# Layer norms with their running sums in PSUM, squares on ScalarE, and the last down pieces ordered by output halves

**Profiler page.** How to read it: one execution, slowest core, us unless ns; L and a number is a source line. 1 busy time by engine, 2 the same in 40 slices (tenths; PEclk the granted TensorE clock), 3 DMA queues, 4 the chain that set the end, 5 groups by cost and what they waited for, 6 DMA issues and landing times.

```text
span 1082.5 us, 15639 instructions
## 1 busy us (share of the span) xinstructions
PE 1049.4 (97%) x6164; PEld 805.5 (74%) x6164; DVE 662.6 (61%) x912; ACT 535.1 (49%) x814; POOL 90.1 (8%) x101
## 2 busy tenths in 40 slices
PE   8998999999899999999999999999999999999995
PEld 7976888888799788886657886557887557887562
DVE  6878645545668789982039884119975109986104
ACT  5674534444357657771047772128764108765102
POOL 0002000000100039930000000000000000000002
PEclk9998999999999999999999999999999999999997
DMA  9933655454262419998999999999999999999991
GB/s 381 405 110 140 252 180 200 184 194 176 99 232 103 159 61 381 371 377 352 421 421 421 421 421 376 423 420 420 422 420 376 422 420 421 421 420 377 420 417 46
DMA packets 48012, 343.28 MB, mean 317 GB/s; under 512 B 5360, under 2 KB 5488, under 8 KB 6592
## 3 DMA queue, kind: packets, MB, share of 16 engines
q1 hardware_dynamic: 46656, 336.09, 76.8%
q0 software_dynamic: 992, 5.56, 1.5%
q10 hardware_dynamic: 288, 0.59, 0.1%
HBM read 341.17 MB, written 1.05 MB: 316 GB/s over the span
## 4 chain that ended last, share of the span: by engine, by line
PE 86%; DVE 7%; ACT 4%; issue 1%; DMA 1%; DVEq 0%; ACTq 0%
PE bank L816 14%; PE bank L566 13%; PE bank L568 12%; PE bank L567 12%; PE bank L807 6%; PE bank L718 6%; PE bank L721 6%; PE bank L724 6%; PE bank L793 3%; DVE wlo L1599 2%; PE bank L560 1%; PE bank L739 1%; PE bank L880 1%; PE bank L798 1%; ACT whi L971 1%
## 5 line engine op out<-in xcount | busy, mean ns | idle before, releaser
L1599 DVE TENSOR_TENSOR wlo<-raw,whi 128x1024 fp32r<-128x1024 f32 x260 | 306.4, 1231 | 18.8 <-ACT whi L1152 17.7
L1152 ACT ACTIVATE whi<-raw 128x1024 fp32r<-128x1024 f32 x260 | 255.9, 1052 | 2.4 <-PE bank L568 2.4
L568 PE MATMUL bank<-whi,al 128*128 128x512 f32 (+1 forms) x624 | 234.6, 376 | 0.0
L816 PE MATMUL bank<-raw,xg 128*64 128x256 f32 x1408 | 161.6, 380 | 0.0
L1277 DVE TENSOR_TENSOR wlo<-raw,whi 128x1024 fp32r<-128x1024 f32 x110 | 130.4, 1221 | 27.2 <-ACT whi L971 26.4
L1651 DVE TENSOR_TENSOR he<-he,bank 128x128 f32<-128x128 f32 x44 | 12.7, 288 | 219.2 <-ACT he L1207 219.2
L566 PE MATMUL bank<-whi,xgh 128*128 128x512 f32 x352 | 142.5, 405 | 3.3 <-DVE wlo L1599 2.9
L567 PE MATMUL bank<-wlo,xgh 128*128 128x512 f32 x352 | 137.1, 389 | 0.0
L568 PEld LDWEIGHTS bank<-whi,al 128*128 128x128 f32 x624 | 118.2, 189 | 22.1
L816 PEld LDWEIGHTS bank<-raw,xg 128*64 128x64 f32 x1408 | 98.5, 137 | 46.0 <-issue 2.2
L971 ACT ACTIVATE whi<-raw 128x1024 fp32r<-128x1024 f32 x114 | 115.3, 1057 | 23.1 <-PE bank L568 17.4
(11 more groups left out here) (283 smaller groups left out, 1360.2 us busy)
## 6 DMA issues: line engine op xcount, KB each, us to landing
raw<-W SPq DMA_DIRECT2D x319, 1024.0 KB, 11.4
scr<-gb_d POOLq DMA_DIRECT2D x3, 1024.0 KB, 5.0
scr<-wbd_d POOLq DMA_DIRECT2D x2, 512.0 KB, 6.2
x<-gb_d POOLq DMA_DIRECT2D x1, 1024.0 KB, 9.3
out_d<-acc SPq DMA_DIRECT2D x4, 256.0 KB, 2.0
x<-x_d SPq DMA_DIRECT2D x1, 512.0 KB, 4.2
x<-x_d ACTq DMA_DIRECT2D x1, 512.0 KB, 7.8
rtab<-rt_d POOLq DMA_DIRECT2D x1, 228.0 KB, 2.8
```

Of the source, the lines that this page charges most:

```text
L568: return nc.tensor.matmul(out, sl, mh, start=False, stop=last, skip_group_check=True)
L816: last = nc.tensor.matmul(bank[n * NARROW:(n + 1) * NARROW, c % 2, 0:FC].rearrange("p (a n) -> p a n", a=2), xg[:, kk, :], gu[:, :, n * P: ...
L1152: nc.scalar.activation(whi[:, q % SPLIT, h * HW:(h + 1) * HW], raw[:, i % RING, h * HW:(h + 1) * HW], ACT.Copy).then_inc(hi_rdy, 1)
L1599: V.tensor_tensor(wlo[:, q % SPLIT, h * HW:(h + 1) * HW], raw[:, i % RING, h * HW:(h + 1) * HW], whi[:, q % SPLIT, h * HW:(h + 1) * HW].bi ...
```

**Starting point.**

- median of the runs: 1084.34 us
- profiled execution, its span: 1084.33 us, 1082.5 us
- busy share PE, DVE, ACT, POOL: 97%, 61%, 49%, 8%
- residual (L1310), both halves of a tile: 1.28 us
- `bn_stats` (L1320), both halves: 1.28 us
- aggregate and epsilon (L1323, L1324): 0.21 and 0.15 us
- scaling passes (L1331, L1340), both halves: 1.40 and 1.42 us
- copy of a 128x512 bank by ScalarE (L982): 0.60 us
- dense norm, tile 0: residual starts, first half of `x` is read by TensorE: 283.27, 288.42 us

**Reference program.**

```python
def layer_norm(x, g, b):
    xf = x.astype(F32)
    mu = jnp.mean(xf, axis=-1, keepdims=True)
    var = jnp.mean(jnp.square(xf - mu), axis=-1, keepdims=True)
    return ((xf - mu) * lax.rsqrt(var + LN_EPS) * g.astype(F32) + b.astype(F32)).astype(x.dtype)
...
    for l in range(DEPTH):
        mix = hybrid_mixer(x, ...)
        x = layer_norm(DEEPNORM_ALPHA * x + mix, ln1_g[l], ln1_b[l])
        ffn = swiglu(x, ...) if l % 2 == 0 else moe_swiglu(x, ...)
        x = layer_norm(DEEPNORM_ALPHA * x + ffn, ln2_g[l], ln2_b[l])
```

**Change tried.** In the three norms the residual is written back into its PSUM bank, and its accumulator gives the sum of each half; VectorE makes the negative mean of them. ScalarE squares the two halves from PSUM with the mean as bias and sums them; VectorE's first scaling pass writes to banks 6 and 7, and ScalarE's second half waits until VectorE has read that bank. The root takes scale and bias from the two sums. The last two down pieces are multiplied one output half (512 columns of one token tile) after the other, each half but the last signals when it is complete, and both slots are freed by the last half. Warming matmuls write to other banks. The last norm of the kernel keeps its form under new names (`last_stats`, `last_scale`).

```diff
@@ PE, mixer: the last two pieces of the output projection @@
                 for t in range(NT):
-                    for j in range(2, 4):
-                        pe.wait_ge(yl_rdy, 4 * l + j + 1)
-                        down(p0 + 7 + j, heads(j), False, j == 3, t)
+                    for n in range(2):
+                        for j in range(2, 4):
+                            pe.wait_ge(yl_rdy, 4 * l + j + 1)
+                            down_half(p0 + 7 + j, heads(j), j == 3, t, n, t == NT - 1 and n == 1, j == 3)
+
+            def down_half(p, act_t, last_piece, t, n, frees, signals):
+
+                for k in range(2):
+                    piece(p, k)
+                    sh, sl = act_t(t, k)
+                    at = slice(k * HW + n * 512, k * HW + (n + 1) * 512)
+                    last = three(bank[:, 2 + 2 * t + n, :], sh, sl, whi[:, p % SPLIT, at], wlo[:, p % SPLIT, at],
+                                 False, last_piece and k == 1)
+                    if frees:
+                        last.then_inc(used, 1)
+                if signals and not frees:
+                    last.then_inc(y_ps, 1)
@@ down @@
                     if t == NT - 1:
                         last.then_inc(used, 1)
-                if last_piece and t == 0:
-                    last.then_inc(y0_ps, 1)
@@ PE, dense @@
-                keep_warm(WARM["mixer"], 6)
+                keep_warm(WARM["mixer"], 0)
...
-                for i, (kind, c) in enumerate(FFORDER):
+                for i, (kind, c) in enumerate(FFORDER[:T_MID]):
                     if i < 2:
...
                     for t in range(NT):
@@ -781,10 +799,31 @@
                             if kind == "A":
                                 pe.wait_ge(h_rdy, NT * (c - 1) + t + 1)
                             gate_up_tile(i, "AB".index(kind), t)
-                        if i == T_MID and t == 0:
-                            turn_h(NCH - 1)
                     if i in T_AFTER:
                         turn_h(T_AFTER[i])
+
+                p = MIXP + T_MID
+                (h0, l0), (h1, l1) = hbuf
+
+                def even(t, k):
+                    return h0[:, t, k * P:(k + 1) * P], l0[:, t, k * P:(k + 1) * P]
+
+                def odd(t, k):
+                    return h1[:, t, k * P:(k + 1) * P], l1[:, t, k * P:(k + 1) * P]
+
+                pe.wait_ge(hTl_rdy, NCH - 1)
+                for k in range(2):
+                    piece(p, k)
+                    downmm(p % SPLIT, k, odd(0, k), False, False, 0)
+                    if k == 0:
+                        turn_h(NCH - 1)
+                down_half(p, odd, False, 1, 0, False, False)
+                pe.wait_ge(hTl_rdy, NCH)
+                down_half(p + 1, even, True, 0, 0, False, True)
+                down_half(p + 1, even, True, 0, 1, False, True)
+                down_half(p + 1, even, True, 1, 0, False, True)
+                down_half(p, odd, False, 1, 1, True, False)
+                down_half(p + 1, even, True, 1, 1, True, True)
@@ PE, router @@
             def router():
-                keep_warm(WARM["last_mixer"], 6)
+                keep_warm(WARM["last_mixer"], 0)
                 transpose_x(3, 0)
-                keep_warm(WARM["tile"], 6, htl[:, :, :].rearrange("p t n -> p (t n)"))
+                keep_warm(WARM["tile"], 3, htl[:, :, :].rearrange("p t n -> p (t n)"))
@@ ScalarE, std @@
                 if ph % 2:
                     nc.scalar.activation(junk[:, ph:ph + 1], ident[:, 0:1], ACT.Sqrt)
                 for t in range(NT):
-                    act.wait_ge(var_rdy, NT * ph + t + 1)
-                    nc.scalar.activation(rstd[:, t:t + 1], mv[:, t, 1:2], ACT.Sqrt).then_inc(std_rdy, 1)
+                    act.wait_ge(mean_rdy, NT * ph + t + 1)
+                    for n in (1, 0):
+                        if n == 0:
+                            act.wait_ge(z_rdy, NT * ph + t + 1)
+                        nc.scalar.activation(sq[:, n], bank[:, 2 + 2 * t + n, :], ACT.Square, bias=mv[:, t, 0:1],
+                                             accum_out=ss[:, t, n:n + 1]).then_inc(ss_rdy, 1)
+                    act.wait_ge(ss_rdy, 2 * (NT * ph + t + 1))
+                    act.wait_ge(ve_rdy, NT * ph + t + 1)
+                    nc.scalar.activation(rstd[:, t:t + 1], ss[:, t, 0:1], ACT.Sqrt, bias=ss[:, t, 2:3],
+                                         scale=1.0 / D).then_inc(std_rdy, 1)
                     if split:
                         split_x(ph + 1, t)
...
@@ VectorE, norm @@
 
             def norm(ph, last_piece):
 
-                src, g2 = (acc, gbx) if ph == 3 else (x, gb)
-
-                def residual(t):
-                    if t == 0:
-                        dve.wait_ge(y0_ps, ph + 1)
-                    else:
-                        dve.wait_ge(used, 2 * last_piece)
-                    marks = []
+                def start(t):
                     for n in range(2):
-                        sl = x[:, t, n * 512:(n + 1) * 512]
-                        V.scalar_tensor_tensor(sl, sl, ALPHA, bank[:, 2 + 2 * t + n, :], ALU.mult,
-                                               ALU.add).then_inc(chain.sem, 1)
-                        chain.k += 1
-                        marks.append(chain.base + chain.k)
-                    return marks
-
-                def stats(t, marks):
-                    for n in range(2):
-                        if marks:
-                            dve.wait_ge(chain.sem, marks[n])
-                        V.bn_stats(bnst[:, t, n, :], src[:, t, n * 512:(n + 1) * 512]).then_inc(chain.sem, 1)
-                        chain.k += 1
-                    dve.wait_ge(chain.sem, chain.base + chain.k)
-                    link(V.bn_aggr(mv[:, t, :], bnst[:, t].rearrange("p a b -> p (a b)")))
-                    V.tensor_scalar_add(mv[:, t, 1:2], mv[:, t, 1:2], EPS).then_inc(var_rdy, 1)
+                        if t == 1 and n == 1:
+                            dve.wait_ge(used, 2 * last_piece)
+                        else:
+                            dve.wait_ge(y_ps, 3 * ph + 2 * t + n + 1)
+                        y = bank[:, 2 + 2 * t + n, :]
+                        chain.mark(V.scalar_tensor_tensor(y, x[:, t, n * 512:(n + 1) * 512], ALPHA, y, ALU.mult, ALU.add,
+                                                          accum_out=bnst[:, t, n, 0:1]))
+                    chain.settle()
+                    V.tensor_scalar(mv[:, t, 0:1], bnst[:, t, 0, 0:1], bnst[:, t, 1, 0:1], -1.0 / D, ALU.add,
+                                    ALU.mult).then_inc(mean_rdy, 1)
 
                 def scale(t):
                     dve.wait_ge(gb_in, 16 * (ph + 1))
-                    marks = []
+                    dve.wait_ge(mean_rdy, NT * ph + t + 1)
+                    zb = 6
                     for n in range(2):
-                        sl = src[:, t, n * 512:(n + 1) * 512]
-                        V.scalar_tensor_tensor(sl, sl, mv[:, t, 0:1], g2[:, 0, n * 512:(n + 1) * 512],
-                                               ALU.subtract, ALU.mult).then_inc(chain.sem, 1)
-                        chain.k += 1
-                        marks.append(chain.base + chain.k)
+                        ins = V.scalar_tensor_tensor(bank[:, zb + n, :], bank[:, 2 + 2 * t + n, :], mv[:, t, 0:1],
+                                                     gb[:, 0, n * 512:(n + 1) * 512], ALU.add, ALU.mult)
+                        if n == 0:
+                            ins.then_inc(z_rdy, 1)
+                            dve.wait_ge(ss_rdy, 2 * (NT * ph + t) + 1)
+                            V.tensor_scalar(ss[:, t, 2:3], ss[:, t, 1:2], 1.0 / D, EPS, ALU.mult, ALU.add).then_inc(ve_rdy, 1)
+                        else:
+                            chain.mark(ins)
                     dve.wait_ge(std_rdy, NT * ph + t + 1)
                     link(V.reciprocal(rstd[:, t:t + 1], rstd[:, t:t + 1]))
                     for n in range(2):
-                        sl = src[:, t, n * 512:(n + 1) * 512]
-                        dve.wait_ge(chain.sem, marks[n])
-                        V.scalar_tensor_tensor(sl, sl, rstd[:, t:t + 1], g2[:, 1, n * 512:(n + 1) * 512],
+                        at = slice(n * 512, (n + 1) * 512)
+                        V.scalar_tensor_tensor(x[:, t, at], bank[:, zb + n, :], rstd[:, t:t + 1], gb[:, 1, at],
                                                ALU.mult, ALU.add).then_inc(x_rdy, 1)
 
-                if ph == 3:
-                    return stats, scale
-                stats(0, residual(0))
+                start(0)
                 scale(0)
-                marks = residual(1)
+                start(1)
                 if ph < 2:
                     split_x(ph + 1, 0)
-                stats(1, marks)
                 scale(1)
                 if ph == 2:
                     split_x(ph + 1, 0)
```

More of the change, by code:

```diff
@@ L150, in build @@
         rstd = sb("rstd", [P, NT])
+        ss = sb("ss", [P, NT, 3])
         extra_i = sb("extra_i", [P, 1], I32)
```

(41 more changed lines are left out.)

**Outcome.** New time over old: 1.0032, so close to no change.

The changed kernel takes 1088.74 us (median of seven runs, 1085.84 to 1089.29) against 1083.83 us before (median of seven, 1083.40 to 1087.44). The ratio is 1.0032 with a 95% interval of 1.0019 to 1.0045: slower, by 2 to 5 us.

The account below looks back on a forecast made before the run. TensorE was taken to wait at three norms between down projection and transposes. Gains of 1.2, less 0.5 and 0.2, plus a share of the clock's 3 us, made about 1.6 us won: 1082.7 us, range 1079.3 to 1086.0.

Parts of the forecast that it names:

- The step that failed: At the three norms: only TensorE's span from finished down projection to tile 0's transposes changes; the rest does not see it.
- later slots, later copies: Before the norms: last output half frees weight slots, so ScalarE's last weight copies, ahead of the norm, slip 1 to 4 us.
- the cover: Second mixer's norm: residual starts 1.5 us later, about covered by shorter chain and eighteen warming matmuls; 0.2 us lost at most.
- The dense norm: Dense norm: late copy and table load put the first half at 289.7 instead of 288.4; tile 1 catches up; loss 0.5 us.
- The prediction's own case for a slower kernel: Dense norm: later squares idle TensorE until its clock falls, costing 3 us, giving 1087 us; slower was given 0.18.
- The shorter chain: One tile's norm, residual to first output half: fewer statistics passes, two ScalarE squares added; about 4.1 us instead of 5.1.
- the scaling pass beside GpSimd: First norm: VectorE's scaling pass, 5.43 us beside GpSimd against 1.40 elsewhere, should be freed by one operand in PSUM.
- the warming matmuls: Dense norm: twelve warming matmuls hold TensorE to 288.7 anyway, against a first half at 289.7 instead of 288.4.

**Why the prediction was wrong.**

It forecast 1082.7 us, range 1079.3 to 1086.0, with the new norm's gain slightly larger than the delays around it. The change is slower, 1088.74 us against 1083.83. The main cause is the order of the last down pieces by output halves, not the norm: with the new norm and the old order the kernel took 1078.13 us (ratio 0.9934, 0.9914 to 0.9953), with the old norm and the order by halves 1093.75 us (1.0081, 1.0065 to 1.0098). With the old order in the two mixers alone it took 1081.66 us, so of the 10.6 us between the change and the new norm alone the mixers' order costs 6.2 and the dense layer's 4.4.

- **The step that failed** is the opening one, that the change acts only between a finished down projection and the transposes, and that the rest of the span does not see it. The order by halves acts inside the down projection: after six matmuls on the second-to-last piece, instead of after twelve, TensorE stands before the last one, whose low part VectorE has not made yet. TensorE's way through the last two pieces grew from 11.0 to 12.5 us at each of the two mixers. When tile 0 took its pieces whole again and everything else stayed, 3.0 us came back (1085.15 us). The sum of the prediction had no term for this, and it is half of the 6.0 us between forecast and result. The kernel waits for the low part ahead of all three products of a block, though the first, high by high, does not use it; whether a later wait would have saved part of the loss was not tried.
- **Right: later slots, later copies.** The prediction saw that the slots are freed by the last half, and that ScalarE's copies stand ahead of the norm in its queue. It had the squares of the first norm near 90.5 and the second mixer's residual 1.5 us later. In the change they came at 92.90 and 3.1 us later (371.62 and 376.68, less the 1.94 us by which the whole mixer was late), but most of the difference is the wait of the point above. With tile 0's pieces whole and the slots still freed late, the squares came at 91.35, in a run whose last pieces began 0.5 us later than before, and the residual 1.7 us later, counted from the start of the mixer's last two pieces. What failed here is the cover: the shorter chain and the eighteen warming matmuls were to leave 0.2 us lost at most, and in that run, from warming to the transposes, 1.2 us were lost (5.24 against 4.08 before).
- **The dense norm:** 0.5 us were forecast as lost, since tile 1 would catch up. Until tile 1's matmuls 2.0 us were lost. The copies and the table load came as forecast (the load ends at 287.25 against 287.2), the first half of `x` at 290.2 against 289.7, and tile 0's first matmul 2.1 us later than before (292.99 against 290.88). Tile 1 hardly caught up: from there to its matmuls the change needs 6.33 us, the kernel before 6.47, the run with the table load moved ahead of the copies 5.45. The granted clock was 0.88 over 14 us, a mix of its levels of 2.4 and 1.2 GHz, in the change, and 1.00 in that run and before. The prediction's own case for a slower kernel named this fall, at 3 us and 1087 us in all. It happened, but it cost 0.9 us by these two traces, and it is not the main cause: with the table load moved the kernel was still at 1086.79 us. Nor is it shown that the late squares brought it about: the kernel before with one unused tile declared had 0.88 over the same 14 us, with the gaps of the kernel before.
- **The shorter chain:** about 4.1 us instead of 5.1 was the estimate from residual to first half. Where nothing held it up it measured 4.7 us (376.68 to 381.37). What the chain gains was listed too short, and that is part of the difference: ScalarE's accumulator is read by an instruction of 0.19 us behind each square of 0.67, VectorE's by one of 0.14 us behind each residual of 0.69. The Trainium skill, "VectorE: DVE Perf Modes", section "Two Vector instructions with no wait between them", says that a VectorE operation which also writes out its accumulator is two instructions; the trace agrees, with the 0.14 us.
- **Right: the scaling pass beside GpSimd.** The pass of before took 5.43 us with both tile operands in SBUF, against 1.40 elsewhere. The prediction expected one of them in PSUM to free it. It did: the pass took 0.75 us a half while GpSimd worked from 87.97 to 92.70 (new norm, old order), and tile 0 was transposed 2.7 us earlier than before. The Trainium skill, "SBUF — State Buffer", section "Who interferes with whom", says that a VectorE instruction with two SBUF inputs contends with a GpSimd instruction that reads SBUF; the traces agree, with those two numbers.
- **Right: the warming matmuls** were said to hold TensorE at the dense norm whatever the norm does, and they bound tile 0 even in the best order: warming at 281.72, transposes 2.73 us later, the same 2.73 us as before.

Profile against profile, the sum closes: 0.6 us were lost before the first mixer's last pieces, in code that the change does not touch; 0.2 net from there to tile 1's transposes in the dense layer, where the wait of 1.5 us was mostly won back by the new norm and a clock of 0.85 instead of 0.67; 0.9 won in the dense layer's matmuls; 2.0 lost at the dense norm; 2.7 at the second mixer's end; 0.8 came back in the router and the experts. That is 3.8 us, the difference of the spans (1082.5 and 1086.3). The 0.6 us do not follow the order of the pieces but go with the clock at the start of the program. In the eight traces the granted clock from 8 to 18 us was 0.83 five times, and the first mixer's last pieces began at 79.4 to 79.7 us; three times it was 0.66 or 0.67, the change among them, and they began at 80.2 to 80.7 us.

**What to carry to other kernels.**

A new order of matmuls moves two things at once: when each operand is first needed, and when each buffer is last read. Before it is taken, look up on the timeline when the producer finishes the operand that is now needed sooner, and which engine waits for the buffer that is now freed later and what else stands behind that wait in its queue. A gain on the consumer's side (here 0.66% with the new norm, some 0.1% of it from the place of a tile, as told below) can be given back whole by such an order; test the two parts of a change apart.

**What the runs showed that was not expected.**

- The place of a tile in SBUF changes TensorE's speed. With 24 bytes per partition declared ahead of them, matmuls with `yh` and `yl` as the stationary side took 389 to 391 ns where they had taken 395 to 397, and the dense chunks 16.79 us each where they had taken 16.81 and 16.97 in turn. It gave the changed kernel about 0.9 us that neither of its parts was meant to bring. All eight traces agree: with them the matmuls take 393 to 397 ns in the two without the new tile, 389 to 392 in the six with it. Which property of the address does it was not tried.
- The granted clock is not set by the length of the last gaps alone. Behind the first norm, gaps of 0.63 us before and 1.50 us behind the transposes were followed by 0.83 over 10 us with the new norm and the old order, and gaps of 0.62 and 1.50 us by 1.00 with only the mixers in the old order. Behind the dense norm a gap of 1.56 us before the transposes went with 0.88, and none before them, with the same 1.50 us behind, with 1.00; but none before them and 1.14 us behind went with 1.00 in the kernel before and with 0.88 when one unused tile was declared in it. Each of these is one execution.
